# Packed neighbourhood scores, four-bank score runs, smaller last stores and a longer planning reach in a hybrid diffusion trunk

## The diff under test

Four things change together. (1) A half's four-row score tile shares a pair of banks with an eight-row one (320 + 160 = 480 columns a head), so that a head pair and half has 6 units where it had 8; the exp takes the whole unit, while the bias multiplication and the products stay one for each tile. (2) Scores are issued as runs of two units into four banks (0 to 3), with one wait ahead of the run; in the prompt group both sequences of a head pair make such a run. (3) `EARLY` goes from 15 to 60 us. (4) The output of a block is stored in parts of 4, 2, 1 and 1 chunks of 256 KB, where it was two parts of 4.

```diff
+YPARTS = ((0, 4), (4, 6), (6, 7), (7, 8))
...
 RG = [[(0, 0, 8, 0, 4), (1, 0, 8, 0, 0), (2, 4, 8, 1, 0)], [(1, 8, 12, 0, 8), (2, 8, 16, 1, 4), (3, 8, 16, 1, 0)]]
-UNITS = [[("c", c, 0) for c in range(2)] + [("r", rg, b) for rg in RG[hf] for b in range(2)] for hf in range(2)]
+
+
+def unit_tiles(hf):
+
+    long = [rg for rg in RG[hf] if rg[2] - rg[1] == 8]
+    short = [rg for rg in RG[hf] if rg[2] - rg[1] == 4]
+    out = [("c", 512, [(c, 0, 0)]) for c in range(2)]
+    for b in range(2):
+        out += [("r", 480, [(long[0], b, 0), (short[0], b, 320)]), ("r", 320, [(long[1], b, 0)])]
+    return out
+
+
+UNITS = [unit_tiles(hf) for hf in range(2)]
+LAST = len(UNITS[0]) - 1
 
 
 def unit_cost(u):
-    return 1.3 if u[0] == "c" else (0.95 if u[1][2] - u[1][1] == 8 else 0.6)
+    return {512: 1.3, 480: 1.25, 320: 0.95}[u[1]]
...
-ROUNDS, EARLY, SPARE, FILLER = 3, 15.0, 0.0, 5.0
+ROUNDS, EARLY, SPARE, FILLER = 3, 60.0, 0.0, 5.0
...
             def even_P_scores(l):
                 m = AM["P", l]
                 for j in range(4):
+                    yield T["h", "P", l, j, 0]
+                    scoring.add(("P", l))
+                    score, before = [], []
                     for s in range(2):
-                        yield T["h", "P", l, j, s]
-                        scoring.add(("P", l))
-                        lab = (l, j, s)
-                        sc, before = pair_banks(j * 2 + s, T["h", "P", l, j, s] + 2.0, ("eps",) + lab, ("epx",) + lab)
-                        for w in after("pe", *before, ("qkn", "P", l, 0, 0, j), ("qkc", l, j)):
-                            pe.wait_ge(*w)
+                        sc, freed = pair_banks(s, T["h", "P", l, j, s] + 2.0, ("eps", l, j, s), ("epx", l, j, s))
+                        score.append(sc)
+                        before += freed
+                    for w in after("pe", *before, ("qkn", "P", l, 0, 0, j), ("qkc", l, j)):
+                        pe.wait_ge(*w)
+                    for s in range(2):
                         for c in range(2):
                             for a in range(2):
-                                i = mm(sc[:, a * 512 + c * 256:a * 512 + (c + 1) * 256], m.k[hv[a], j, s * 256 + c * 128:s * 256 + (c + 1) * 128],
+                                i = mm(score[s][:, a * 512 + c * 256:a * 512 + (c + 1) * 256], m.k[hv[a], j, s * 256 + c * 128:s * 256 + (c + 1) * 128],
                                        m.q[hv[a], j, s * 256:(s + 1) * 256], True, True)
-                        i.then_inc(*done("scores in PSUM", "eps", *lab))
+                        i.then_inc(*done("scores in PSUM", "eps", l, j, s))
...
             def even_S_scores(l):
-                m, n_ = AM["S", l], 0
+                m = AM["S", l]
                 qs = lambda a, j: m.q[hv[a], j, :].rearrange("p (r x) -> p r x", x=64)
                 for j in range(4):
                     for hf in range(2):
-                        for n, (kind, rg, b) in enumerate(UNITS[hf]):
-                            yield T["h", "S", l, j, hf, n]
+                        for n0 in range(0, LAST + 1, 2):
+                            run, score, before, need = UNITS[hf][n0:n0 + 2], [], [], []
+                            yield T["h", "S", l, j, hf, n0]
                             scoring.add(("S", l))
-                            lab = (l, j, hf, n)
-                            sc, before = pair_banks(n_, T["h", "S", l, j, hf, n] + 2.0, ("ess",) + lab, ("esx",) + lab)
-                            n_ += 1
-                            need = [("kc", l)] if kind == "c" else [("qkn", "S", l, 1, rg[0] // 2, j)]
+                            for x, (kind, cols, parts) in enumerate(run):
+                                lab = (l, j, hf, n0 + x)
+                                sc, freed = pair_banks(x, T["h", "S", l, j, hf, n0 + x] + 2.0, ("ess",) + lab, ("esx",) + lab)
+                                score.append(sc)
+                                before += freed
+                                need += [("kc", l)] if kind == "c" else [("qkn", "S", l, 1, rg[0] // 2, j) for rg, b, o in parts]
                             for w in after("pe", *before, ("qkn", "S", l, 0, hf, j), *need):
                                 pe.wait_ge(*w)
-                            for a in range(2):
-                                if kind == "c":
-                                    i = mm(sc[:, a * 512:(a + 1) * 512], m.kc[hv[a], j, rg * 128:(rg + 1) * 128],
-                                           m.q[hv[a], j, hf * 512:(hf + 1) * 512], True, True)
-                                else:
-                                    c, r0, r1, u, i0 = rg
-                                    i = mm(sc[:, a * 512:a * 512 + (r1 - r0) * 40].rearrange("p (r x) -> p r x", x=40),
-                                           m.k[hv[a], j, kvt(c, b) * 128:kvt(c, b) * 128 + 128], qs(a, j)[:, r0:r1, b * 24:b * 24 + 40], True, True)
-                            i.then_inc(*done("scores in PSUM", "ess", *lab))
+                            for x, (kind, cols, parts) in enumerate(run):
+                                sc = score[x]
+                                for rg, b, o in parts:
+                                    for a in range(2):
+                                        if kind == "c":
+                                            i = mm(sc[:, a * 512:(a + 1) * 512], m.kc[hv[a], j, rg * 128:(rg + 1) * 128],
+                                                   m.q[hv[a], j, hf * 512:(hf + 1) * 512], True, True)
+                                        else:
+                                            c, r0, r1, u, i0 = rg
+                                            i = mm(sc[:, a * 512 + o:a * 512 + o + (r1 - r0) * 40].rearrange("p (r x) -> p r x", x=40),
+                                                   m.k[hv[a], j, kvt(c, b) * 128:kvt(c, b) * 128 + 128], qs(a, j)[:, r0:r1, b * 24:b * 24 + 40], True, True)
+                                i.then_inc(*done("scores in PSUM", "ess", l, j, hf, n0 + x))
...
                             if kind != "c":
-                                nc_ = (rg[2] - rg[1]) * 40
-                                o, s = [z.rearrange("p (a x) -> p a x", a=2)[:, :, 0:nc_] for z in (o, s)]
+                                o, s = [z.rearrange("p (a x) -> p a x", a=2)[:, :, 0:cols] for z in (o, s)]
                             act.activation(out=o, in_=s, func=AF.Exp).then_inc(*done("exps", "esx", *lab))
...
-                            c, r0, r1, u, i0 = rg
-                            lab, nr = (l, j, hf, n), r1 - r0
+                            yield T["h", "S", l, j, hf, n] + 1.5, 0.16 * len(parts) + cols * 0.00105
+                            lab = (l, j, hf, n)
                             p = m.Pr[m.rPr.of(("esx",) + lab)]
-                            tv = m.tt[m.rtt.of(("tab", l, j))].rearrange("p (a s) (b x) -> p a s b x", a=2, b=2)[:, :, u, b, i0 * 40:(i0 + nr) * 40]
+                            tv = m.tt[m.rtt.of(("tab", l, j))].rearrange("p (a s) (b x) -> p a s b x", a=2, b=2)
                             for w in after("dve", ("esx",) + lab, ("masked", l, j)):
                                 dve.wait_ge(*w)
-                            dve.tensor_tensor(out=two(p, nr * 40), in0=two(p, nr * 40), in1=tv, op=ALU.mult).then_inc(*done("S biased exps", "esm", *lab))
+                            for (c, r0, r1, u, i0), b, o in parts:
+                                w = (r1 - r0) * 40
+                                i = dve.tensor_tensor(out=two(p, o, w), in0=two(p, o, w), in1=tv[:, :, u, b, i0 * 40:i0 * 40 + w], op=ALU.mult)
+                            i.then_inc(*done("S biased exps", "esm", *lab))
...
-                    for x in range(2):
-                        n0 = x * 4
-                        yield T["mf", G.name, 3, k, n0 + 3] + 3.5
-                        for w in after("sp", ("ym", G.name, 3, k, n0 + 3)):
+                    for x, (n0, n1) in enumerate(YPARTS):
+                        yield T["mf", G.name, 3, k, n1 - 1] + 3.5
+                        for w in after("sp", ("ym", G.name, 3, k, n1 - 1)):
                             sp.wait_ge(*w)
-                        sp.dma_start(out=y_out[:, n0:n0 + 4, blk(tb)], in_=yT[:, n0:n0 + 4, blk(tb)]).then_inc(
+                        sp.dma_start(out=y_out[:, n0:n1, blk(tb)], in_=yT[:, n0:n1, blk(tb)]).then_inc(
                             *landed("y stored", "yst", G.name, k, x))
```

More of the change, by code:

```diff
@@ L831, in free_odd @@
                 return [("mf", "S", l - 1, 1, 7), ("opv", l, 7, 1)]
-            return [("mf", "P", l - 1, 0, 7), ("esv", l - 1, 3, 1, 7)]
+            return [("mf", "P", l - 1, 0, 7), ("esv", l - 1, 3, 1, LAST)]
         def free_loads(G, l):
-            return [("opv", l, 7, 1), ("esv", l - 1, 3, 1, 7)] if G is GS else free_odd(G, l)
+            return [("opv", l, 7, 1), ("esv", l - 1, 3, 1, LAST)] if G is GS else free_odd(G, l)
         def free_PA(G, l):
@@ L1114, in even_S_sums @@
                     for hf in range(2):
```

(49 more changed lines are left out.)

## The program it belongs to

```python
def dense_attn(q, k, v):          # prompt group, 8 heads of 64
    s = einsum('bqhd,bkhd->bhqk', q, k) * d ** -0.5
    return einsum('bhqk,bkhd->bqhd', softmax(s), v)

def na_latent(q, k, v, k_ctx, v_ctx, rpb):
    # each query block of 16 columns reads KH=8 grid rows x 32 gathered columns
    s_loc = einsum('brcqhd,brkcjhd->bhrcqkj', qg, kb) * scale + bias
    s_loc = where(valid, s_loc, NEG_INF)
    s_ctx = einsum('brcqhd,bmhd->bhrcqm', qg, k_ctx) * scale     # 256 context keys
    p = softmax(concatenate([s_loc, s_ctx], -1))
    return p_loc @ vb + p_ctx @ v_ctx

for l in range(4):
    # adaLN modulation from c and c_ctx, RMS norm
    if l % 2 == 0:   # short gated conv || attention (P: dense_attn, S: na_latent), w_out
        ...
    else:            # multi-scale pooling || latent attention, w_out
        ...
    y = y + g1 * mix
    y = y + g2 * sq_relu_mlp(modulate(y), w1, w2)    # 1024 -> 4096 -> 1024
```

## The kernel as it stood

| | value |
|---|---|
| median of 3 runs | 2353.07 us (2350.67 to 2607.27) |
| the profiled execution: its time, and the span of its slowest core | 2347.22 us, 2345.7 us |
| PE busy | 2242.3 us (96%) |
| DVE, ACT, POOL busy | 1198.6, 1099.8, 392.8 us |
| mean granted TensorE clock, core 4 | 0.992 |
| PE busy in 1220 to 1510 us / in 1750 to 2060 us | 278.94 of 290 / 299.71 of 310 us |
| chain that ended last: PE, DMA, issue | 87%, 6%, 2% |

### Its profile

One profiled execution on the slowest core, in us unless ns is written; L12 is line 12 of the kernel. 1 busy time (PEld: TensorE's weight loads), 2 busy tenths in 40 slices (PEclk: granted clock), 3 DMA queues, 4 the chain that ended last, 5 costly groups with the idle time before them and its releaser, 6 DMA issues.

```text
span 2345.7 us, 40872 instructions; the slowest of 8 cores (2328.7 to 2345.7 us)
## 1 busy us (share of the span) xinstructions
PE 2242.3 (96%) x14074; PEld 1104.5 (47%) x14074; DVE 1198.6 (51%) x2000; ACT 1099.8 (47%) x1765; POOL 392.8 (17%) x695
## 2 busy tenths in 40 slices
PE   3899999999999999999999999999999999999998
PEld 1444344445544655454444544444554456544444
DVE  3645655554457623644446545564544773255444
ACT  2655743432537487542335545554242666843110
POOL 2410112211113301211012100121111341011000
PEclk9999999999999999999999999999999999999999
DMA  9776567977573647779566566669676446336444
GB/s 193 165 114 121 101 120 130 174 121 124 100 133 61 113 75 122 120 145 165 90 115 114 102 111 119 111 110 156 107 132 114 69 86 106 67 62 128 81 72 117
DMA packets 89174, 267.86 MB, mean 114 GB/s; under 512 B 18192, under 2 KB 23696, under 8 KB 88976
## 3 DMA queue, kind: packets, MB, share of 16 engines
q0 software_dynamic: 76544, 245.17, 61.1%
q1 hardware_dynamic: 12432, 20.09, 2.6%
HBM read 492.41 MB, written 11.67 MB: 215 GB/s over the span
## 4 chain that ended last, share of the span: by engine, by line
PE 87%; DMA 6%; issue 2%; ACT 2%; DVE 2%; POOL 1%; ACTq 0%; DVEq 0%; POOLq 0%; SPq 0%
PE psall L890 86%; DMA arena<-ada_w 1%; DMA WC<-even_w_out 1%; DMA WC<-even_w_in 1%; DMA WC<-ada_w 1%; DMA WC<-odd_w_out 1%; DMA WC<-mlp_w 1%; PE psall L1257 0%; DMA arena<-rpbx 0%; ACT arena L1590 0%; DVE NT L1839 0%; ACT RS L1497 0%; DMA WC<-odd_w_in 0%; ACT arena L1738 0%; DVE arena L1996 0%
## 5 line engine op out<-in xcount | busy, mean ns | idle before, releaser
L890 PE MATMUL psall<-arena 128*128 128x512 bf16 (+11 forms) x4920 | 775.8, 307 | 13.7 <-DVE arena L2041 3.4
L890 PE MATMUL psall<-hT,WC 128*128 128x512 bf16 x2608 | 623.8, 384 | 25.9 <-DVE arena L2006 5.3
L890 PEld LDWEIGHTS psall<-arena 128*128 128x128 bf16 (+2 forms) x4920 | 365.9, 97 | 408.0 <-issue 71.6
L1857 DVE SCALAR_TENSOR_TENSOR yT<-psall,mod,yT 128x512 f32<-128x512 f32 x480 | 358.8, 749 | 370.1 <-PE psall L890 367.6
L890 PE MATMUL psall<-hT,arena 128*128 128x512 bf16 x2072 | 476.5, 379 | 0.0
L1871 DVE SCALAR_TENSOR_TENSOR arena<-psall,arena 128x512 bf16<-128x512 f32 x384 | 264.0, 689 | 348.0 <-ACT arena L1486 345.4
L1486 ACT ACTIVATE arena<-psall 128x512 bf16<-128x512 f32 x384 | 228.6, 596 | 430.7 <-PE psall L890 425.6
L890 PEld LDWEIGHTS psall<-hT,WC 128*128 128x128 bf16 x2608 | 248.4, 99 | 319.3 <-issue 50.2
L890 PE MATMUL psall<-arena,WC 128*128 128x512 bf16 x1408 | 339.2, 382 | 7.8 <-DMA WC<-even_w_out 5.7
L890 PEld LDWEIGHTS psall<-hT,arena 128*128 128x128 bf16 x2072 | 200.0, 98 | 228.8 <-issue 1.1
L1448 ACT ACTIVATE SQn<-yT 128x512 bf16<-128x512 f32 x168 | 105.1, 627 | 227.3 <-DVE yT L1857 143.2
(11 more groups left out here) (133 smaller groups left out, 1354.4 us busy)
## 6 DMA issues: line engine op xcount, KB each, us to landing
WC<-mlp_w POOLq DMA_DIRECT2D x128, 512.0 KB, 6.5
arena<-mlp_w POOLq DMA_DIRECT2D x128, 512.0 KB, 6.5
WC<-ada_w POOLq DMA_DIRECT2D x76, 512.0 KB, 8.0
WC<-even_w_in POOLq DMA_DIRECT2D x36, 512.0 KB, 11.0
arena<-ada_w POOLq DMA_DIRECT2D x20, 512.0 KB, 15.8
WC<-even_w_out POOLq DMA_DIRECT2D x16, 512.0 KB, 6.8
WC<-odd_w_in POOLq DMA_DIRECT2D x16, 512.0 KB, 7.6
WC<-odd_w_out POOLq DMA_DIRECT2D x16, 512.0 KB, 7.3
```

What stands on the lines that cost most here:

```text
L890: return pe.matmul(out, lhsT=lhsT, rhs=rhs, start=first, stop=last, skip_group_check=shared)
L1857: dve.scalar_tensor_tensor(out=yT[:, n, blk(tb)], in0=x, scalar=mod[:, l, gate + n, G.m:G.m + 1], in1=yT[:, n, blk(tb)], op0=ALU.mult, op1 ...
```

## Forecast, written ahead of the run

The prediction took TensorE to bound the kernel, busy 2242.3 of 2345.7 us. It summed 7 us (merged runs), 2 (last store) and 10 (filled holes) to 19 us off 2353, predicting 2334 us, range 2314 to 2352.

## Timing with the edit

Change in run time: +0.63%.

The changed kernel takes 2368.47 us (median of 6 runs, 2365.34 to 2369.77) beside 2354.2 us for the kernel before (6 runs): ratio 1.0063, 95% interval 1.0053 to 1.0074. The change costs about 15 us; the prediction had 2334 us and a gain.

What follows compares the result with a forecast made beforehand.

Steps and rivals of the forecast that it cites:

- the longer reach lets the planner fill holes, perhaps 10 us: TensorE's idle holes: the longer reach fills them with later work, winning perhaps 10 of about 65 us.
- The step on switches between 64-row and 128-row products: Score runs in sample attention and prompt: about 50 merges, 0.13 us saved for each, 7 us.
- The rival that the prediction named, four banks that must all be free: Runs wait for both exps, 0.5 us at each of 64, plus late weight loads: 2378 us; no chance of its own.
- The step on the last store: End of the kernel: the last store shrinks from 1 MB to 256 KB, an estimated 2 us off.

## Review

### Why the prediction was wrong

**The main cause.** The change makes the kernel 0.63% slower (ratio 1.0063; 2368.47 us beside 2354.2) because the planner's reach, which is how far ahead of its first planned time a step may be placed, went from 15 to 60 us for GpSimd's weight loads too. Put into the kernel before with nothing else, the reach of 60 us cost 0.92% (interval 0.76 to 1.08%); given to GpSimd's loads alone it cost 1.04% (0.86 to 1.22%). With everything but the reach, the kernel was 0.32% faster than before (0.19 to 0.44%). The changed kernel with only the loads held at 15 us, and every other step at 60, took 2337.27 us beside 2346.93 (ratio 0.9973, 0.9946 to 1.0001). A reach of 14 instead of 15 us moved nothing (1.0006, 0.9996 to 1.0017), and all three kernels that let the loads go 60 us ahead were slow, so it is not the luck of one plan. Values between 15 and 60 us were not run.

**The step that failed: "the longer reach lets the planner fill holes, perhaps 10 us".** It had the wrong sign and twice the size: 21 us slower alone (2371.94 beside 2350.96). In this step the prediction thought only of TensorE's work, pulled forward into its holes; that a reshuffled plan can make loads late stood in half a sentence of its rival, without a price. But the same limit governs the place of loads in the plan. GpSimd issues them in the plan's order, so a longer reach changes which load stands ahead of which. In the changed kernel six loads of 512 KB are issued between 948.4 and 951.6 us, most of them for MLP work, and the last tile of layer 1's output weights behind them landed 20.8 us after its issue, where the median near there was 6.1 us before. TensorE stood still for 7.5 us. The six tiles and the late one are 3.67 MB, and from 948 to 975 us the 16 DMA engines were busy for 0.98 of the time at 159 GB/s, which is 4.3 MB: there was no room for the tile to land much sooner behind the six. The kernel before had issued its last output tile at 933.65 us, ahead of such loads. The same six loads stood ahead of that tile when the reach alone was lengthened, for all steps or for the loads alone (18.4 and 19.4 us to landing). Over the whole span TensorE's waits for MLP, modulation and output weights of layer 1 and 3 went from 4.7 to 27.6 us on core 3; with the reach back at 15 us and the rest of the change in place they were 9.3 us. The Trainium skill, "DMA: Bandwidth & Descriptors", section "Issuing engines are not separate DMA queues", says that transfers from all issuing engines run on the same 16 DMA engines and interleave; by that, loads issued early take their share from the one that is needed. The trace fits this, though the seven loads here all come from GpSimd: the DMA share of 940 to 980 us rose from 0.67 to 0.90 while one tile took 20.8 us. The runs do not separate two parts of the whole loss: how much is the shared bandwidth, and how much the changed order of the issues in the plan, which put output weights behind other tiles. In this stretch both act together.

The 10 us that the longer reach was to win did not show either where the loads were kept out of it. With 60 us for every step but the loads the kernel stood at 0.9973 (0.9946 to 1.0001) of the time before, and with 15 us for all steps at 0.9968 (0.9956 to 0.9981). The intervals overlap, so a gain from filled holes is not shown.

**What came on top: the clock.** The mean granted clock of core 3 fell from 0.994 to 0.989. The clock has two levels, 1.2 and 2.4 GHz, and the records have it at the lower one for a time after the long hole: in the stretch of 940 to 980 us it was granted 1.00 before and 0.91 after, with TensorE idle for 7.6 us of it, and 0.59 in the first 4 us after the wait of 7.5 us. Half of the time at the lower level is lost if TensorE is busy in it, so a wait costs more than its own length. With the reach alone lengthened in the kernel before, TensorE's busy time on core 3 rose by 6.6 us for the same matmuls and its idle time by 14.6 us, at a mean clock of 0.987. As an estimate, so, about 7 of those 21 us are the slower clock and 15 are waiting.

**The step on switches between 64-row and 128-row products held, with its sizes off on both sides.** The prediction had about 50 merges at 0.13 us, 7 us. The records of core 3 have 120 separate runs of score products before and 55 after, 65 fewer. The sample's runs went from 107 to 48, where the prediction had some 80 before. The prompt's went from 13 to 7 in both layers together; the prediction had 8 fewer in each layer, but a prompt layer has 8 score units and keeps 4 runs, so at most 4 can go. A merge is worth more than was said. The 0.13 us came from one run of two 320-column pairs that held TensorE for 0.44 us; another held it for 0.37 us. Each run loses about 0.10 us behind its products, whether it has one, two or three pairs (holds of 0.24, 0.37 and 0.44 us), and 0.08 to 0.10 us ahead of them, and so about 0.19 us in all. For 65 merges that would be, as an estimate, 12 us. The Trainium skill, "TensorEngine Tiling (Array Packing)", section "Key Properties", says that a change of the tiling mode drains the engine, while a change of the tile in one mode does not; the trace agrees, since the loss of about 0.2 us comes once for a run and does not grow with its pairs.

**The rival that the prediction named, four banks that must all be free, was real and small.** It was put at 0.5 us for each of 64 runs, in a rival that ended 25 us slower. Those 25 us were not added up (64 times 0.5 is 32), and the change leaves 56 runs, not 64. With the reach at 15, TensorE waited for the neighbourhood exps for 6.9 us with the four-bank runs, against 1.8 us before and 0.9 us with packing alone. One wait of 3.9 us is most of it. So about 5 to 6 us of the 12 are handed back. The sum is near what was measured with the reach at 15 us: 12 less 5 for the waits, and 2 for the store, is 9 us, beside about 7 us (2343.81 against 2350.96). The four-bank runs gained little over packing and small stores alone (ratios 0.9968 and 0.9976, intervals that overlap); that they gain anything by themselves was not shown.

**The step on the last store was right.** 2 us were forecast; the end of the span now comes 3.0 us after the last VectorE instruction, where it came after 5.1 us. The 256 KB store lands in 2.0 us, the 1 MB store in 4.2.

### What to carry to other kernels

A limit on how early a plan may place a step does two jobs: it keeps compute from running ahead, and it sets the order in which the loads are issued. Before it is loosened, ask what it holds back on the queue that issues transfers, and set the two apart; here the compute steps could have the 60 us at no loss against the kernel before, and the loads could not. When a change bundles several parts, run each alone: here one part's 21 us of loss hid some 7 us of gain from the others.

Merging runs of half-height products saves the switch at the ends of a run. A run that takes all the banks of a pool then has to wait for its readers, so count what it gives back.

### What the runs showed of the hardware beyond what was expected

A run of score products in the two halves of the array costs TensorE its products and about 0.2 us, and this did not grow from one pair to three: 0.24 us for one 320-column pair after a lead-in of 0.08 us, and 0.44 us for pairs of 320, 160 and 320 columns after 0.10 us, where the columns by themselves are 0.14 and 0.34 us.

A 512 KB tile of output weights took 20.8 us to land when six other tiles had been issued just ahead of it, where the median of its kind was 7.2 us in the kernel before, and the DMA engines were busy for 0.98 of the time from 948 to 975 us.
